# Column numbering of the first sublayer by tiles, a turned x for the second, and forget bias rows held twice, in a two-layer decoder trunk

### What is the reference?

```python
def reference(x, c, w_ada, b_ada, w_in, ...):        # BATCH 1, SEQ 256, D_MODEL 1024, DEPTH 2, all float32
    cs = silu(c)
    for l in range(DEPTH):
        mod = cs @ w_ada[l] + b_ada[l]                 # 6 vectors of 1024
        sh1, sc1, g1, sh2, sc2, g2 = split(mod, 6)
        u = x * (1 + sc1) + sh1
        y = token_mixer(u, ...)
        x = layer_norm(DN_ALPHA * x + (1 + g1) * y, ln_g[l, 0], ln_b[l, 0])
        u = x * (1 + sc2) + sh2
        y = moe(u, ...)            # top 8 of 64 experts (1024 -> 256 -> 1024, SwiGLU) + a shared one
        x = layer_norm(DN_ALPHA * x + (1 + g2) * y, ln_g[l, 1], ln_b[l, 1])
    return x

def token_mixer(u, w_in, b_forget, b_gate, w_br_fox, w_br_dil, w_o):
    qf, kf, vf, ff, qd, kd, vd, ga, gb = split(u @ w_in)   # 8 heads of 64 in each branch
    log_f = log_sigmoid(ff + b_forget)                     # one column for each of the 8 heads
    y_fox = forgetting_attention(qf, kf, vf, log_f)
    y_dil = dilated_mixture(rotary(qd), rotary(kd), vd)
    merged = sigmoid(ga + b_gate[:D]) * (y_fox @ w_br_fox) + sigmoid(gb + b_gate[D:]) * (y_dil @ w_br_dil)
    return merged @ w_o

def forgetting_attention(q, k, v, log_f):                  # causal, in blocks of 128 queries
    cum = cumsum(log_f)
    s = q @ k.T * scale + cum[queries] - cum[keys]
    return softmax(causal(s)) @ v
```

### Which lines change?

It gives the first sublayer's features the numbering t*128+p: `w_in`, its forget columns and the first two adaLN bias vectors are read from HBM that way, and the column sums of `next_reduced` and the transposes of `x` read contiguous blocks of 128. For the second sublayer, whose weights keep p*8+t, the first norm writes `xs` turned (element p*8+t at t*128+p), so that the same contiguous blocks give its tiles; the second norm reads it back through the turned view. The second sublayer's shift and scale rows are copied turned from PSUM to `parts`, and their bias is now added to the columns afterwards from `adab`. `ncumT` is held on partitions 0 to 7 and 64 to 71, made by two matmuls and two copies in place of one each, and the second head of each pair reads the second copy.

```diff
@@ -212,7 +212,7 @@
         modc = sb("modc", [P, 4, KT])
-        adab = sb("adab", [P, 2, KT])
+        adab = sb("adab", [P, 4, KT])
@@ -225,7 +225,7 @@
         ncum = sb("ncum", [P, TT, NH])
-        ncumT = sb("ncumT", [NH, S])
+        ncumT = sb("ncumT", [P, S])
@@ -281,6 +281,16 @@
+        def by_feature(a):
+            return a.rearrange("p (n t) -> p n t", t=KT)
+        def turned(a, half=None):
+            n = P if half is None else HD
+            at = 0 if half is None else half * HD
+            return a.rearrange("p (t n) -> p n t", t=KT)[:, at:at + n, :]
@@ -377,7 +387,7 @@
             ada = w_ada.rearrange("l (p t) n -> l p t n", t=KT)
-            win = w_in.rearrange("l (p t) n -> l p t n", t=KT)
+            win = w_in.rearrange("l (t p) n -> l p t n", t=KT)
@@ -460,13 +470,14 @@
             def next_biases(l):
-                pool.dma_start(adab[:, :, :], b_ada.rearrange("l (v p t) -> l p v t", p=P, t=KT)[l][:, 0:2, :],
+                pool.dma_start(adab[:, 0:2, :], b_ada.rearrange("l (v t p) -> l p v t", p=P, t=KT)[l][:, 0:2, :],
...
                 pool.wait_ge(x_ready, l * 4 + 2)
-                for dst, src in ((wff[:, :, :], w_in.rearrange("l (p t) n -> l p t n", t=KT)[l][:, :, FF_COL:FF_COL + NH]),
+                for dst, src in ((wff[:, :, :], w_in.rearrange("l (t p) n -> l p t n", t=KT)[l][:, :, FF_COL:FF_COL + NH]),
+                                 (adab[:, 2:4, :], b_ada.rearrange("l (v p t) -> l p v t", p=P, t=KT)[l][:, 3:5, :]),
@@ -481,14 +492,11 @@
                 next_biases((l + 1) % DEPTH)
-                for v in range(2, 6):
-                    if v < 4:
-                        pool.wait_ge(red_ready, reductions(l))
-                    else:
-                        pool.wait_ge(red_ready, reductions(l, v - 1))
+                for v in GATES:
+                    pool.wait_ge(red_ready, reductions(l) if v == 2 else reductions(l, 4))
...
                     pool.memset(parts[v % 2][:, :], 0.0).then_inc(zero_parts, 1)
-                    pool.wait_ge(zero_parts, l * 4 + v - 1)
+                    pool.wait_ge(zero_parts, l * 2 + GATES.index(v) + 1)
@@ -540,13 +548,13 @@
                     for t in range(KT):
-                        m = mm(ps[bank][:, t:t + 1], parts[v % 2][:, t:D:KT], quad[:, 0:1])
+                        m = mm(ps[bank][:, t:t + 1], parts[v % 2][:, t * P:t * P + P], quad[:, 0:1])
...
                 for t in range(KT):
-                    m = mm(ps[7][:, v * KT + t:v * KT + t + 1], parts[v][:, t:D:KT], quad[:, 0:1])
+                    m = mm(ps[7][:, v * KT + t:v * KT + t + 1], parts[v][:, t * P:t * P + P], quad[:, 0:1])
@@ -575,7 +583,7 @@
                     for t in range(KT):
-                        m = nc.tensor.transpose(ps[x_bank(which, tt) + t // 4][:, t % 4 * P:t % 4 * P + P], xs[:, tt, t:D:KT], ident)
+                        m = nc.tensor.transpose(ps[x_bank(which, tt) + t // 4][:, t % 4 * P:t % 4 * P + P], xs[:, tt, t * P:t * P + P], ident)
@@ -587,7 +595,7 @@
                 def forget_logits():
-                    pe.wait_ge(params_in, l * 80 + 80)
+                    pe.wait_ge(params_in, l * 96 + 96)
@@ -601,8 +609,11 @@
                     mm(ps[5][:, NH:2 * NH], tri, nlogf[:, 1, :], False, True)
-                    mm(ps[5][0:NH, P:3 * P], nlogf[:, 0, :], tri_ones, True, False)
-                    mm(ps[5][0:NH, 2 * P:3 * P], nlogf[:, 1, :], tri, False, True).then_inc(cum_ready, 1)
+                    for i in range(2):
+                        mm(ps[5][HD * i:HD * i + NH, P:3 * P], nlogf[:, 0, :], tri_ones, True, False, tile_position=(0, HD * i))
+                    for i in range(2):
+                        m = mm(ps[5][HD * i:HD * i + NH, 2 * P:3 * P], nlogf[:, 1, :], tri, False, True, tile_position=(0, HD * i))
+                    m.then_inc(cum_ready, 1)
@@ -660,8 +671,9 @@
                         for i in range(2 * (kind == 0)):
-                            m = mm(ps[4 + i][:, part(tt)], ident[0:NH, h + i:h + i + 1].to_broadcast([NH, P]), ncumT[:, 0:keys],
-                                   False, True)
+                            rows = slice(HD * i, HD * i + NH)
+                            m = mm(ps[4 + i][:, part(tt)], ident[rows, HD * i + h + i:HD * i + h + i + 1].to_broadcast([NH, P]),
+                                   ncumT[rows, 0:keys], False, True)
@@ -719,7 +731,7 @@
-                pe.wait_ge(cumc_ready, l * 2 + 2)
+                pe.wait_ge(cumc_ready, l * 3 + 3)
@@ -837,7 +849,7 @@
                             for i in range(3):
-                                m = mm(bank[:, 2 * a * P + tt * P:2 * a * P + tt * P + P], xp[:, i, tt, t:D:KT],
+                                m = mm(bank[:, 2 * a * P + tt * P:2 * a * P + tt * P + P], xp[:, i, tt, t * P:t * P + P],
@@ -1081,15 +1093,20 @@
                     if what == "sum":
-                        dve.wait_ge(bias_in[v % 2], l * 32 + 16 * (v // 2))
                         dve.wait_ge(ada_ready, half_sums(l, v, i + 1))
-                        V.tensor_tensor(parts[v % 2][:, half], ps[1][:, :], parts[v % 2][:, half], ALU.add).then_inc(parts_dve, 1)
+                        if v in GATES:
+                            dve.wait_ge(bias_in[v % 2], l * 16 + 16)
+                            m = V.tensor_tensor(parts[v % 2][:, half], ps[1][:, :], parts[v % 2][:, half], ALU.add)
+                        else:
+                            m = V.tensor_copy(turned(parts[v % 2][:, :], i), by_feature(ps[1][:, :]))
+                        m.then_inc(parts_dve, 1)
...
                     else:
-                        m = V.tensor_scalar(modc[:, 2 * (v - 3) + 1, :], ps[1][:, 0:KT], float(v - 3), None, ALU.add)
+                        m = V.scalar_tensor_tensor(modc[:, 2 * (v - 3) + 1, :], ps[1][:, 0:KT], float(v - 3), adab[:, v - 1, :],
+                                                   ALU.add, ALU.add)
@@ -1121,7 +1138,7 @@
                 dve.wait_ge(ff_ready, l + 1)
-                dve.wait_ge(params_in, l * 80 + 80)
+                dve.wait_ge(params_in, l * 96 + 96)
@@ -1130,8 +1147,9 @@
                 V.tensor_copy(ncum[:, :, :], ps[5][:, 0:TT * NH].rearrange("p (t h) -> p t h", t=TT)).then_inc(cumc_ready, 1)
-                V.tensor_copy(ncumT[:, :], ps[5][0:NH, P:3 * P]).then_inc(cumc_ready, 1)
-                dve.wait_ge(cumc_ready, l * 2 + 2)
+                for i in range(2):
+                    V.tensor_copy(ncumT[HD * i:HD * i + NH, :], ps[5][HD * i:HD * i + NH, P:3 * P]).then_inc(cumc_ready, 1)
+                dve.wait_ge(cumc_ready, l * 3 + 3)
@@ -1186,7 +1204,11 @@
                         step(m)
-                        step(V.scalar_tensor_tensor(z[:, tt, :], xs[:, tt, :], ALPHA, z[:, tt, :], ALU.mult, ALU.add))
+                        if which:
+                            step(V.scalar_tensor_tensor(by_feature(z[:, tt, :]), turned(xs[:, tt, :]), ALPHA, by_feature(z[:, tt, :]),
+                                                        ALU.mult, ALU.add))
+                        else:
+                            step(V.scalar_tensor_tensor(z[:, tt, :], xs[:, tt, :], ALPHA, z[:, tt, :], ALU.mult, ALU.add))
@@ -1199,8 +1221,12 @@
                         step(V.scalar_tensor_tensor(z[:, tt, :], z[:, tt, :], mv[:, tt, 0:1], lnp[:, 0, :], ALU.subtract, ALU.mult))
-                        V.scalar_tensor_tensor(xs[:, tt, :], z[:, tt, :], rstd[:, tt:tt + 1], lnp[:, 1, :], ALU.mult, ALU.add)\
-                            .then_inc(x_ready, 1)
+                        if which:
+                            m = V.scalar_tensor_tensor(xs[:, tt, :], z[:, tt, :], rstd[:, tt:tt + 1], lnp[:, 1, :], ALU.mult, ALU.add)
+                        else:
+                            m = V.scalar_tensor_tensor(turned(xs[:, tt, :]), by_feature(z[:, tt, :]), rstd[:, tt:tt + 1],
+                                                       by_feature(lnp[:, 1, :]), ALU.mult, ALU.add)
+                        m.then_inc(x_ready, 1)
```

### Where does the old version spend its time?

One profiled execution on the slowest core, in us unless ns is written; L12 is line 12 of the kernel. 1 busy time (PEld: TensorE's weight loads), 2 busy tenths in 40 slices (PEclk: granted clock), 3 DMA queues, 4 the chain that ended last, 5 costly groups with the idle time before them and its releaser, 6 DMA issues.

```text
span 1671.6 us, 26249 instructions
## 1 busy us (share of the span) xinstructions
PE 1585.4 (95%) x9912; PEld 825.6 (49%) x9912; DVE 532.0 (32%) x1258; ACT 408.7 (24%) x781; POOL 45.2 (3%) x49
## 2 busy tenths in 40 slices
PE   5999999989999999999969999999899999999995
PEld 3477767653334444444335776748444433344442
DVE  0012332343333333333332133334233333332335
ACT  1102230212222222222220222312222222222222
POOL 2000000110000000000020000002000000000000
PEclk8999999989999999999979999998999999999997
DMA  9941774649999999999974247537699999999992
GB/s 334 350 151 59 278 268 146 256 180 422 422 422 422 421 422 421 422 421 422 392 260 159 101 151 266 188 145 308 270 421 422 421 422 421 422 422 422 422 422 106
DMA packets 116102, 535.10 MB, mean 320 GB/s; under 512 B 8928, under 2 KB 8976, under 8 KB 66128
## 3 DMA queue, kind: packets, MB, share of 16 engines
q1 hardware_dynamic: 114096, 529.46, 79.0%
q0 software_dynamic: 1952, 4.93, 1.0%
HBM read 533.31 MB, written 1.05 MB: 320 GB/s over the span
## 4 chain that ended last, share of the span: by engine, by line
PE 89%; DMA 5%; DVE 3%; issue 2%; SPq 1%; ACT 1%; DVEq 0%; PEldq 0%; ACTq 0%
PE ps L510 85%; DMA ring<-in_w_exp_up 4%; PE ps L879 2%; DMA cst<-in_constants 1%; SPq L393 1%; PE ps L705 1%; DVE mid L1279 0%; PE ps L578 0%; DVE wide L1201 0%; ACT mid L927 0%; DVE wide L1189 0%; DVE wide L1187 0%; ACT wide L927 0%; PE ps L906 0%; PE ps L880 0%
## 5 line engine op out<-in xcount | busy, mean ns | idle before, releaser
L510 PE MATMUL ps<-ring,mid 128*64 128x512 f32 (+1 forms) x2208 | 526.6, 598 | 17.8 <-DMA ring<-in_w_exp_up 8.0
L510 PEld LDWEIGHTS ps<-ring,mid 128*64 128x64 f32 (+1 forms) x2208 | 184.2, 141 | 345.6 <-issue 344.6
L510 PE MATMUL ps<-ring,small 128*32 128x512 f32 x2048 | 233.0, 595 | 0.0
L510 PE MATMUL ps<-uT,ring 128*128 128x256 f32 (+1 forms) x1024 | 212.8, 367 | 0.5 <-ACT wide L927 0.5
L510 PEld LDWEIGHTS ps<-uT,ring 128*128 128x128 f32 x1024 | 179.8, 199 | 28.2 <-issue 7.7
L927 ACT ACTIVATE small<-ps 128x256 f32<-128x256 f32 (+2 forms) x160 | 58.0, 363 | 421.3 <-PE ps L510 309.4
L510 PEld LDWEIGHTS ps<-mid,wide 128*128 128x128 bf16 x1632 | 112.7, 149 | 86.5 <-issue 79.1
L1333 DVE SCALAR_TENSOR_TENSOR wide<-ps,wslot,wide 128x512 f32<-128x512 f32 x128 | 96.1, 751 | 166.3 <-ACT wide L927 166.3
L927 ACT ACTIVATE wide<-ps,wslot 128x512 bf16<-128x512 f32 x128 | 88.0, 687 | 241.4 <-PE ps L510 241.4
L510 PE MATMUL ps<-mid,wide 128*128 128x128 bf16 x1632 | 130.2, 231 | 5.8 <-DVE mid L1295 5.8
L510 PEld LDWEIGHTS ps<-ring,small 128*32 128x32 f32 x2048 | 60.0, 110 | 119.1 <-issue 114.8
(11 more groups left out here) (145 smaller groups left out, 891.4 us busy)
## 6 DMA issues: line engine op xcount, KB each, us to landing
ring<-in_w_exp_gate SPq DMA_DIRECT2D x128, 1024.0 KB, 14.3
ring<-in_w_exp_up SPq DMA_DIRECT2D x128, 1024.0 KB, 16.2
ring<-in_w_exp_down SPq DMA_DIRECT2D x128, 1024.0 KB, 16.0
ring<-in_w_ada SPq DMA_DIRECT2D x56, 1024.0 KB, 7.9
ring<-in_w_in SPq DMA_DIRECT2D x40, 1024.0 KB, 13.8
ring<-in_w_o SPq DMA_DIRECT2D x8, 1024.0 KB, 13.4
ring<-in_w_br_fox SPq DMA_DIRECT2D x4, 1024.0 KB, 14.7
ring<-in_w_br_dil SPq DMA_DIRECT2D x4, 1024.0 KB, 6.7
```

Source lines behind the costliest of these rows:

```text
L510: return nc.tensor.matmul(dst, lhsT, rhs, start=start, stop=stop, **kw)
```

### What were the times without the change?

| what | value |
|---|---|
| median of three runs | 1681.42 us (1680.21 to 1682.46) |
| profiled execution: time, span of the trace | 1673.71 us, 1671.6 us |
| TensorE (PE) busy | 1585.4 us, 95% |
| VectorE (DVE), ScalarE (ACT), GpSimd (POOL) busy | 532.0, 408.7, 45.2 us |
| granted TensorE clock, mean | 0.97 of full speed |
| first expert loop, and second | from 362.5 to 833.9 us, from about 1176 to 1650 us |
| gate columns of one head at full clock | 3.72 us |
| gate columns that follow the two column-sum groups of the first layer's heads | 4.72 and 4.41 us |
| router columns of the first 128 tokens, and of the second, which follow the next layer's column sums | 1.99 and 3.66 us |
| norm before the second layer: TensorE idle until x is there | 11.2 us |

### What was predicted before the run?

TensorE sets the pace ahead of the expert loops, which end on the DMA stream. Column sums 19 us, clock 8, bias 5 and gather 1, less 1 to 2 for VectorE, make about 31 us: 1651 us, between 1640 and 1675.

### Did it help?

Faster: a run takes 1.7% less time than it did.

| | before | after |
|---|---|---|
| median | 1680.82 us (1679.56 to 1682.46, 4 runs) | 1651.89 us (1647.14 to 1656.22, 4 runs) |
| profiled execution: time, span | 1673.71, 1671.6 us | 1655.81, 1653.9 us |
| TensorE (PE) busy | 1585.4 us | 1550.9 us |
| VectorE (DVE) busy | 532.0 us | 542.2 us |
| mean granted clock of the profiled execution | 0.97 | 0.971 |

The ratio is 0.9831 with an interval of 0.9809 to 0.9853: 1.7% faster, 28.9 us by the medians. A second comparison, on the chip that also ran the parts of the change, gave 0.9843 (0.9811 to 0.9875), 25.0 us.

The account below looks back on a forecast made before the run.

Parts of the forecast that it names:

- the main mechanism: Column sums: the strided weight load, not the array, makes passes slow, 234 ns against 113 ns for a contiguous block.
- the clock term: Work behind the column-sum groups: shorter groups keep the clock from falling, giving back an estimated 8 us of at most 12.
- the cost of the new layout of x: VectorE work on the turned x: longer reads and writes cost 1 to 2 us in all.
- The worry that passes with one moving column are slow in themselves: Column sums: such passes may be slow whatever the stride; then only 6 us or so of gain remain.
- The direct term: Column sums in heads, after the first norm and at the start: 120 ns less a pass, together 19 us.
- The 32 passes at the start: Column sums at the kernel's start: 120 ns less a pass gives 3.8 us.
- The groups in the heads and behind the first norm: Column sums: four groups of 16 in the heads give 7.5 us, two of 32 after the first norm 7.7.
- The bias rows: Forget bias matmuls of two heads pair up on different row groups: about 0.6 us a pair, 5 us for eight.
- The gather: Expert loops: they end on the DMA stream, so a faster gather is worth about 1 us in all.
- The way to slower: One-column passes stay slow and VectorE takes two or three times as long over turned x: 1688 us; chance of slower 0.04.

### Why was the prediction right, and which terms were off?

The forecast was 1651 us, a gain of about 31 us by its sum, and the time was 1651.9 us, a gain of 28.9. On the chip that ran the parts, the whole change gained 25.0 us. So the sum was 2 to 6 us too high, and that it came out within 1 us is in part luck: the main mechanism was right, the clock term was too large, and the cost of the new layout of x was too small.

**The main cause is the strided float32 weight load of the column sums, as forecast.** With only these matmuls given contiguous blocks, the kernel took 1659.7 us beside 1678.8 before: 19.1 of the 25.0 us. In the heads a pass fell from 226 ns (3.61 us for 16 from start to start; the forecast's 234 ns came from the length of the group) to 106 ns, and the busy time of all 160 fell from 38.1 to 21.6 us. The worry that passes with one moving column are slow in themselves is refuted, since they still move one column. The Trainium skill (page "SBUF — State Buffer", section "Door 1: The DMA port swizzle") says that reads are at full rate within a 16-byte line and pay for each crossing to a new one, which leaves four float32 as the free stride. For these loads, eight float32 apart, the trace agrees. For the transposes of x it hardly shows: at the same stride and full clock 8 of them took 1.06 us before and 1.04 with contiguous blocks, with a mean load of 207 and 183 ns over all of them.

**The direct term was right in size, and depends on the clock.** The prediction took 120 ns off each of 160 passes, 19 us; busy time fell by 16.5 us in the profile set against the one before, by 19.2 in a second profile of the same kernel, and by 18.8 with the sums changed alone. It noted that the strided pass takes the same time at either clock, but not that the contiguous one would not: at a clock of 0.50 it takes 216 to 218 ns. The 32 passes at the start, forecast to give 3.8 us, fell from 7.77 to 6.99 us where they ran at half clock, and to 4.25 in the second profile. The groups in the heads and behind the first norm gave 7.6 and 8.1 us from start to start, against the 7.5 and 7.7 forecast.

**The clock gave back less than the 8 us estimated.** The argument was that shorter groups of column sums keep the clock from falling and so speed up what follows. In the heads it went so: the stage from the first scores to the branches fell from 116.4 to 107.0 us in the first layer and from 116.8 to 107.0 in the second, and of the first layer's 9.4 us the sums explain 3.8 and the bias rows 2.6, which leaves 2.9 for the clock. That share differs from kernel to kernel: with the sums changed alone the first layer's stage fell by 5.1 us, which leaves 1.3. Behind the first norm it failed: the clock stayed at 1.00 through the shorter sums, but router and shared expert ran at 0.62 and 0.76 right behind them and took 12.5 us in place of 12.1. The sums alone gave 19.1 us in all, where their direct and clock terms had promised 27; with 18.8 of them direct, the clock's net share is an estimated 1 us or so, within what the runs can tell.

**The bias rows were right.** Put on different rows, the bias matmuls of two heads were to overlap and give 5 us, and alone they took the kernel to 1674.3 us, 4.5 less. Such a pair now takes 0.42 us in place of 0.64, as the scores beside it do.

**The gather was rightly put at almost nothing.** The forecast was about 1 us, since the expert loops end on their weight stream. Its loads got faster (149 to 99 ns, 14 us of TensorE time in the loops), but the kernel with the column sums and bias rows alone took 1653.7 us and the whole change 1653.8. The loops move 421 to 422 GB/s of expert weights before and after, and TensorE waited 18.5 us for them in place of 8.0.

**The costs of the turned x were put too low.** The forecast was 1 to 2 us in all for longer VectorE work. The turned read and write take about 1.56 times as long. The writes lie behind other work of TensorE, but the reads are in the chain at the end of each layer: TensorE's wait at the end of the first layer grew from 11.2 to 12.8 us, and the norm at the end of the kernel, from its first multiplication to its last write, from 14.2 to 15.6, 3 us together. The way to slower, column sums unchanged and VectorE two or three times as slow, did not come about on either count. Two costs were not foreseen. The first sublayer's bias, now read element by element, delays the first weights: the first matmul started at 12.9 us in place of 10.8, and at 10.9 with the old order of that load put back. And in all four profiles of kernels with the new layout, in none of the four without, the clock fell in the first layer behind the forget logits and in the branches (some 3.3 and 1.6 us); why is open. In the times all that the new layout of x gives and costs cancels to within the runs' spread.

### What carries over to other kernels?

Look at the mean weight load of each group beside others of its shape: 334 ns against some 190 to 210 pointed to three quarters of the gain here, on matmuls that do next to no work. Make the operand contiguous where it is written by an engine with slack, and before turning a layout through the kernel, try the turned write of that one operand: it gave 19.1 of the 25.0 us, the bias rows most of the rest, and the new layout of x nothing that the times show. Put no value on a faster stage in a loop that ends on its DMA stream, and count passes at both clocks when the stage before leaves the clock low.

### What did the runs show of the hardware?

- A weight load of 128x128 float32 with elements 32 bytes apart paces passes of one moving column at 226 to 240 ns, at a granted clock of 0.90 as of 0.50; a contiguous one at 106 to 109 ns at full clock (2.4 GHz) and 216 to 218 at half (1.2 GHz). At half clock the stride costs only a tenth. The Trainium skill ("TensorE: Matmul & The Clock Gate", section "LDWEIGHTS (loading the stationary operand)") puts a load at columns/1.2 ns; for 128 columns that is an estimate of 107 ns. The pace of contiguous passes agrees at full clock, though the record of a single load is longer (220 ns on the mean of all 160); at half clock and at the wide stride it does not, and the measured times above decide.
- With bf16 elements 16 bytes apart the mean load took 149 ns against 99 contiguous, but twelve passes only 0.89 against 0.77 us from start to start.
- VectorE, on float32 with 512 bytes between neighbours, took 2014 ns to write and 1906 ns to read 1024 elements on each of 128 partitions, against 1285 and 1225.
- Doubling the contiguous column sums, 16 to 32 passes, brought the clock behind them in the heads from 1.00 to 0.62 and the gate columns there from 3.62 to 5.62 us; 16 strided passes had brought them to 4.72. Matmuls with next to no moving columns can thus cost time twice: in themselves, and in what follows.
